# Weights made behind their gelu, single last batches and a norm by halves at the end of a retrieval layer

## The diff under test

A batch's weights are computed right behind the last product of the same batch (and that pick's routing step), instead of behind the next batch's first product. Picks 126 and 127 become batches of their own. The first half of the result has its own semaphore; the sum of squares is made by halves, VectorE multiplies each half by the gate row before the inverse root is known, and then scales by the root and adds x in one operation per half, each followed by its store.

```diff
-        BATCHES = NPICK // BATCH
+        BATCHES = NPICK // BATCH + 1
+
+        def picks(b):
+            if b >= BATCHES - 2:
+                return range(NPICK - BATCHES + b, NPICK - BATCHES + b + 1)
+            return range(b * BATCH, (b + 1) * BATCH)
+
+        last_picks = {picks(b)[-1]: b for b in range(BATCHES)}
...
@@ TensorE, add_rows
+                        if n == NPICK - 1 and h == 0:
+                            last.then_inc(f_half, 1)
...
@@ ScalarE, after the picks
             nc.scalar.activation(spare[:, 2:3], eps[:], ACT.Sqrt)
+            act.wait_ge(f_half, 1)
+            nc.scalar.activation(prod[:, 0:HALF], bank(F_BANKS), ACT.Square, accum_out=ssq[:, TT + 2:TT + 3]).then_inc(f_ssq, 1)
             act.wait_ge(f_mm, NPICK)
-            nc.scalar.activation(prod, banks(F_BANKS), ACT.Square, accum_out=ssq[:, TT + 2:TT + 3]).then_inc(f_ssq, 1)
+            nc.scalar.activation(prod[:, HALF:], bank(F_BANKS + 1), ACT.Square, accum_out=y_rest[:, 0:1]).then_inc(f_ssq, 1)
+            act.wait_ge(f_ssq, 2)
             act.wait_ge(f_ms, 1)
-            nc.scalar.activation(std[:, TT + 2:TT + 3], std[:, TT + 2:TT + 3], ACT.Sqrt).then_inc(f_std, 1)
+            nc.scalar.activation(std[:, TT + 2:TT + 3], y_rest[:, 0:1], ACT.Sqrt, bias=y_rest[:, 1:2],
+                                 scale=1.0 / D).then_inc(f_std, 1)
...
@@ VectorE
                 product(n)
-                if n % BATCH == 0 and n >= BATCH:
-                    weights(n // BATCH - 1)
                 if h + 2 < PH:
                     route_step(h + 2, i)
                 elif n == TOPK * (PH - 2) + 2:
                     gates(PH - 1)
-            weights(BATCHES - 1)
-
-            inverse(TT + 2, f_ssq, f_ms, f_std)
-            c.then_wait(v, nc.vector.scalar_tensor_tensor(work, banks(F_BANKS), rstd[:, TT + 2:TT + 3], row(3), ALU.mult,
-                                                          ALU.mult))
-            for h in range(NH):
-                cols = slice(h * HALF, (h + 1) * HALF)
-                nc.vector.tensor_tensor(x_own[:, cols], x_own[:, cols], work[:, cols], ALU.add).then_inc(out_done, 1)
+                if n in last_picks:
+                    weights(last_picks[n])
+
+            for half in range(NH):
+                cols = slice(half * HALF, (half + 1) * HALF)
+                v.wait_ge(f_ssq, half + 1)
+                if half == 0:
+                    nc.vector.tensor_scalar(y_rest[:, 1:2], ssq[:, TT + 2:TT + 3], 1.0 / D, EPS, ALU.mult,
+                                            ALU.add).then_inc(f_ms, 1)
+                c.up(nc.vector.tensor_tensor(work[:, cols], bank(F_BANKS + half), row(3)[:, cols], ALU.mult))
+            v.wait_ge(f_std, 1)
+            c.up(nc.vector.reciprocal(rstd[:, TT + 2:TT + 3], std[:, TT + 2:TT + 3]))
+            v.wait_ge(dve, c.n)
+            for half in range(NH):
+                cols = slice(half * HALF, (half + 1) * HALF)
+                nc.vector.scalar_tensor_tensor(x_own[:, cols], work[:, cols], rstd[:, TT + 2:TT + 3], x_own[:, cols],
+                                               ALU.mult, ALU.add).then_inc(out_done, 1)
```

More of the change, by code:

```diff
@@ L380, in build @@
         f_mm = sem("f_mm")
+        f_half = sem("f_half")
         f_ssq = sem("f_ssq")
@@ L777, in add_rows @@
             def add_rows(b):
-                for i in range(BATCH):
-                    n = b * BATCH + i
+                for n in picks(b):
                     pe.wait_ge(diag_done, n + 1)
@@ L982, in diagonals @@
                 act.wait_ge(weight_done, b + 1)
-                for n in range(b * BATCH, (b + 1) * BATCH):
+                for n in picks(b):
                     if n >= DIAGS:
@@ L989, in gelus @@
             def gelus(b):
-                cols = slice(b * BATCH, (b + 1) * BATCH)
-                act.wait_ge(dot_done, (b + 1) * BATCH)
+                cols = slice(picks(b)[0], picks(b)[-1] + 1)
+                act.wait_ge(dot_done, picks(b)[-1] + 1)
                 nc.scalar.activation(gelu[:, cols], dots[:, cols], ACT.Gelu_apprx_tanh).then_inc(gelu_done, 1)
@@ L1231, in row @@
                 return macc[:, which, :]
[L1233 to L1239, removed]
             v.wait_ge(gate_read, NH)
```

## What the kernel has to compute

```python
def peer_ffn(h, w_q, sub_keys, u_emb, v_emb):      # per token: 8 heads x 16 picks of 16384 experts
    ...                                            # idx, g: the picks and their softmax weights
    act = jax.nn.gelu(jnp.einsum("nd,nhkd->nhk", hc, u_emb[idx]))
    return jnp.einsum("nhk,nhkd->nd", g * act, v_emb[idx])

# in reference(), behind it; D = 1024
x_lat = x_lat + gt2 * rms_norm(f_lat, g_post_ffn[layer])
```

## The kernel as it stood

| | before |
|---|---|
| median of 3 runs | 635.67 us (635.27 to 639.32) |
| the profiled execution's own time | 635.52 us |
| its span in the profile (slowest core; cores 628.2 to 633.7) | 633.7 us |
| busy in the span: PE / DVE / ACT / POOL | 74% / 59% / 27% / 20% |
| software DMA queue (the gathers) | 134.23 MB, 62.5% of the DMA engines' time |

### Profiler output for the unedited kernel

How to read it: one execution, slowest core, us unless ns; L and a number is a source line. 1 busy time by engine, 2 the same in 40 slices (tenths; PEclk the granted TensorE clock), 3 DMA queues, 4 the chain that set the end, 5 groups by cost and what they waited for, 6 DMA issues and landing times.

```text
span 633.7 us, 5895 instructions; the slowest of 8 cores (628.2 to 633.7 us)
## 1 busy us (share of the span) xinstructions
PE 466.1 (74%) x1838; PEld 231.1 (36%) x1844; DVE 371.8 (59%) x989; ACT 169.5 (27%) x399; POOL 124.9 (20%) x139
## 2 busy tenths in 40 slices
PE   2468899998998656686767778768767667676774
PEld 0027655553554632242333334324322222222221
DVE  0059899986887865655545655555555554343443
ACT  1168542234524211311311311221131131111112
POOL 2000000000000332223322322233232323233200
PEclk9997999999999879898999988789888898889788
DMA  8993988496969899999999999999999999999991
GB/s 234 341 312 103 311 287 231 158 293 235 337 221 315 319 302 337 345 338 337 328 336 344 339 342 340 322 344 335 342 337 343 335 341 338 330 344 336 340 337 39
DMA packets 30433, 192.46 MB, mean 304 GB/s; under 512 B 3329, under 2 KB 3585, under 8 KB 9793
## 3 DMA queue, kind: packets, MB, share of 16 engines
q0 software_dynamic: 18432, 134.23, 62.5%
q1 hardware_dynamic: 11970, 57.86, 27.8%
HBM read 191.55 MB, written 0.52 MB: 303 GB/s over the span
## 4 chain that ended last, share of the span: by engine, by line
DMA 58%; DVE 17%; PE 13%; issue 6%; ACT 2%; SPq 2%; POOL 1%; DVEq 0%
DMA wide_reg<-in_peer_uv,idx 23%; DMA ada_reg<-in_peer_uv,idx 19%; DMA macc<-in_peer_uv,idx 9%; PE ps L786 8%; DMA wide_reg<-in_w_in_t 5%; DVE conv_reg L1138 5%; DVE macc L1124 4%; PE ps L577 2%; DMA ada_reg<-in_w_ada 2%; DVE wide_reg L1065 2%; DVE wide_reg L1087 1%; PE ps L673 1%; ACT conv_reg L986 1%; SPq L469 1%; SPq L477 1%
## 5 line engine op out<-in xcount | busy, mean ns | idle before, releaser
L1435 DVE CUSTOM_DVE_ANT_0 wide_reg<-wide_reg,ps 128x1024 f32<-128x1024 f32 x63 | 76.9, 1221 | 94.9 <-DMA wide_reg<-in_peer_uv,idx 94.9
L1041 POOL DMA_INDIRECT ada_reg<-in_peer_uv,idx x52 | 48.9, 941 | 320.7 <-DVE idx L1375 210.8
L1435 DVE CUSTOM_DVE_ANT_0 wide_reg<-ada_reg,ps 128x1024 f32<-128x1024 f32 x52 | 63.5, 1221 | 76.8 <-DMA ada_reg<-in_peer_uv,idx 76.8
L786 PE MATMUL ps<-wide_reg 128*128 128x512 f32 x132 | 67.2, 653 | 19.0 <-ACT wide_reg L986 19.0
L786 PE MATMUL ps<-ada_reg,conv_reg 128*128 128x512 f32 x112 | 58.7, 673 | 29.8 <-ACT conv_reg L986 29.8
L1041 POOL DMA_INDIRECT wide_reg<-in_peer_uv,idx x63 | 59.4, 944 | 104.8 <-PE ps L786 103.3
L786 PE MATMUL ps<-wide_reg,conv_reg 128*128 128x512 f32 x120 | 60.7, 649 | 18.7 <-ACT conv_reg L986 18.7
L786 PE MATMUL ps<-ada_reg,wide_reg 128*128 128x512 f32 x96 | 50.9, 678 | 21.4 <-ACT wide_reg L986 21.4
L577 PE MATMUL ps<-wide_reg 128*128 128x158 bf16 (+2 forms) x480 | 57.1, 282 | 6.1 <-DVE wide_reg L1087 4.2
L992 ACT ACTIVATE conv_reg<-conv_reg 128x2 f32<-128x2 f32 x64 | 13.0, 203 | 144.4 <-DVE conv_reg L1435 144.4
L786 PEld LDWEIGHTS ps<-wide_reg 128*128 128x128 f32 x132 | 27.0, 211 | 60.1 <-issue 31.2
(11 more groups left out here) (186 smaller groups left out, 547.5 us busy)
## 6 DMA issues: line engine op xcount, KB each, us to landing
ada_reg<-in_w_ada SPq DMA_DIRECT2D x20, 1024.0 KB, 8.8
wide_reg<-in_w_in_t SPq DMA_DIRECT2D x20, 512.0 KB, 6.7
wide_reg<-in_w_out SPq DMA_DIRECT2D x4, 1024.0 KB, 13.6
qkv_reg<-in_wq_t SPq DMA_DIRECT2D x4, 1024.0 KB, 25.4
slab_reg<-in_xs SPq DMA_DIRECT2D x6, 512.0 KB, 22.6
qkv_reg<-in_w_ada SPq DMA_DIRECT2D x3, 1024.0 KB, 21.9
slab_reg<-in_wq_t SPq DMA_DIRECT2D x3, 1024.0 KB, 17.1
slab_reg<-in_bias SPq DMA_DIRECT2D x5, 288.0 KB, 7.4
```

The source lines that it names most:

```text
L786: last = nc.tensor.matmul(bank(F_BANKS + h), diag[n % DIAGS], uv_buf[n % PAIR_BUFS][:, D + h * HALF:D + (h + 1) * HALF], start=(n == 0), s ...
L1041: pool.indirect_dma_start(uv_buf[n % PAIR_BUFS], None, io["peer_uv"], bass.IndirectOffsetOnAxis(ap=idx[:, n:n + 1], axis=0)).then_inc(uv_i ...
L1435: nc.vector.tensor_tensor_reduce(prod, uv_buf[n % PAIR_BUFS][:, 0:D], banks(Y_BANKS), 1.0, 0.0, ALU.mult, ALU.add, dots[:, n:n + 1]).then_ ...
```

## On the chip

Run time stayed within half a per cent, down by 0.49%.

| | before | after |
|---|---|---|
| median of the runs | 636.23 us (9 runs, 634.44 to 656.65) | 633.08 us (9 runs, 632.26 to 635.35) |
| ratio to before, 95% interval | | 0.9951 (0.9931 to 0.9971) |
| the profiled execution's own time | 635.52 us | 634.13 us |
| its span in the profile, slowest core | 633.7 us (cores 628.2 to 633.7) | 632.2 us (cores 624.2 to 632.2) |
| busy PE / DVE / ACT / POOL | 74% / 59% / 27% / 20% | 75% / 60% / 27% / 20% |

The change makes the kernel 0.49% faster, 3.1 us. The interval allows 1.8 to 4.4 us. The profiled execution of before took 635.52 us and that of after 634.13 us, but a single execution differs from the next by more than that: the verdict rests on the repeated runs.

The account below looks back on a forecast made before the run. The prediction took the gathers to bound the pick loop and put nothing in the sum for it; behind the last landing the last half operation ends at 627.4 instead of 631.0, so 635.7 - 3.6 = 632.1 us, range 629.6 to 634.6.

Parts of the forecast that it names:

- The gathers bound the loop, and earlier weights add nothing to the sum: Pick loop: one 1 MB pick takes about 3.06 us of DMA; buffers freed up to 3 us sooner only lengthen the queue.
- The reading of 322 to 345 GB/s in every slice of the loop but the last: Pick loop: DMA row of the page at 9 in all those slices, taken as the sign that gathers bound it.
- The one or two us that a longer queue might win by smoothing the gathers: Pick loop: a possible extra gain of one or two us beside the sum, if the longer queue smooths the gathers.
- TensorE would end 2.6 us sooner, with a gap ahead of pick 127: Behind the last landing: picks 124 to 126 go ahead, pick 127 starts near 622.2; TensorE ends near 624.0 instead of 626.6.
- ScalarE's table load then sets the end: After the last diagonal near 622.2: 1.28 us load and small Sqrt to 623.7, half squares to near 625.2; ScalarE is the limit.
- From TensorE's end 3.4 us to the last half operation, then the stores as before: Kernel's end: second half product to 625.85, reciprocal to 626.05, two 0.65 us half operations to 627.4 instead of 631.0; stores unchanged.
- A fall of TensorE's clock to its lower level would take 1.2 us back: In the new gap ahead of pick 127: its four matmuls would cost 1.8 us more, losing about 1.2 us of gain.
- The strongest way to the other side, VectorE's waits for the gelu delaying the routing: Pick loop: about 0.3 us, 64 times; if routing held back the gathers' indices, part would show, giving 638 us.

## Afterwards

### Why the prediction was right, and where its size was off

The main cause of the outcome: a fixed stretch of work is left after the last gather has landed, and the change shortens that stretch from 13.4 to 9.6 us on cores at full TensorE clock (from 13.4 to 10.2 us in the mean of all eight cores; that 3.2 us agrees with the measured 3.1 us). The tail is the time from the start of VectorE's product for pick 127, which starts as soon as the last gather has landed, to the end of the core's span. The parts, each the difference of two kernels' tails at full clock: the norm by halves 1.5 us (13.38 to 11.85), the weights made right behind their gelu 0.6 us (11.85 to 11.28), picks 126 and 127 as single batches 1.7 us (11.28 to 9.61). The middle one stands in the tails alone: in device time the kernels with and without it gained 2.2 and 2.0 us, which their intervals don't tell apart.

- *The gathers bound the loop, and earlier weights add nothing to the sum.* Right. With the weights of the first 116 picks put back behind the next batch's first product the kernel took 0.9953 of the time of before, the changed one 0.9951. The change only moved the median time of a gather from issue to landing from 22.1 to 23.2 us; the rate stayed at 338 GB/s at a DMA share of 0.99. The reading of 322 to 345 GB/s in every slice of the loop but the last overlooked its first full slice, at 302 GB/s; nothing hung on it. The one or two us that a longer queue might win by smoothing the gathers did not come: the loop shrank by 0.4 us, less than the 0.7 us between two profiles of the same loop. The Trainium skill, in "DMA: Bandwidth & Descriptors", section "Where 436 GB/s comes from", puts the limit of HBM per core near 358 GB/s; the 338 measured in this loop is 94% of that and so agrees with a loop that more buffers or earlier issues can't shorten.
- *TensorE would end 2.6 us sooner, with a gap ahead of pick 127.* Too much by 0.3 to 0.5 us. It put TensorE's end at 3.9 us behind the start of the last product; at full clock it was 4.13 to 4.37 us. The four matmuls of pick 127 took 1.98 to 2.00 us where they started from idle, and 1.8 us was assumed from a mean over 16. Where the last three landings were each about 2.5 us apart (core 0, for one) the picks queued up and there was no gap at all: 16 matmuls in a row, 7.15 us. The median of TensorE's end moved from 6.46 to 4.13 us, by 2.3 us, not 2.6. The miss cost the forecast little, as its sum ran through ScalarE and not through TensorE's end.
- *ScalarE's table load then sets the end.* Only in part: it is nearly a tie. On core 1 of the changed kernel the chain of waits, which leads back from the last instruction through whatever each one waited for, runs through the load:

```profile
618.20 1.28 ACT L1026
...
619.50 0.20 ACT spare L1026
619.70 0.58 ACT wide_reg L1028 x2
...
620.46 1.21 DVE qkv_reg L1464 x2
```

  On core 2 the chain runs through TensorE's last matmuls instead. At full clock the first square starts 3.5 us behind the last product's start because of the load, and the second at 4.17 to 4.41, right behind TensorE's end at 4.13 to 4.37. The Trainium skill, in "ScalarE: Activation LUTs", section "What ACT_TABLE_LOAD costs", gives 1283 ns for the load and about 1380 ns for a drain with it. The trace agrees with the first (1.28 us) and not with the second: the load starts 0.02 us behind the last diagonal and the next activation 0.01 us behind the load. The sum used the 1.28 us of the trace.
- *From TensorE's end 3.4 us to the last half operation, then the stores as before.* The end point was near, the way to it was not. The prediction's last half operation ended 7.3 us behind the last product's start; on cores at full clock it was 7.1 to 7.3 us. From TensorE's end to there it was 3.0 us, not 3.4, which made up for TensorE's later end. The stores then took 2.4 to 2.5 us to the end of the span, before and after, but 2.7 us on core 2 of before, from which the sum was read. So its tail came to 10.0 us against the measured 9.6. All its terms together gave 3.6 us, and at full clock 3.8 us were won.
- *A fall of TensorE's clock to its lower level would take 1.2 us back.* It was given as a condition beside the sum, and it came on three of eight cores, the slowest among them. There it hit the picks ahead, not pick 127 behind a gap: those cores' clock over the last picks was 0.79 to 0.81, their last 16 matmuls took 8.85 us instead of 7.15, and their tails were 10.7 to 11.4 us, 1.1 to 1.8 us above the 9.6 at full clock. In the loop of before, at a mean of 0.91, such spells already come and go, and the DMA share of 0.99 shows no cost of them there. Whether the change draws them to the last picks isn't settled: of the kernels with single last batches 9 of 24 cores had a clock below 1.00 there, of those with pairs 6 of 24.
- *The strongest way to the other side, VectorE's waits for the gelu delaying the routing.* It did not happen: the loop took 403.1 us after and 403.6 before, and two profiles of the same loop differ by 0.7 us.

The forecast of 632.1 us from 635.67 was a ratio of 0.9944; measured was 0.9951 with an interval of 0.9931 to 0.9971. The 0.5 us between them can't be resolved by the timing. The lower clock in the last picks may be its cause, as the slowest core of the profile won 2.65 us where a core at full clock won 3.8, but no run here shows it: the kernel with the first 116 picks' weights put back had one such core in its profile instead of three, and was not faster (0.9953).

### What to carry to other kernels

Where a loop is bound by transfers, as this one, shortening the chain from a landing to its result is worth something once, behind the last landing, and nothing per turn: measure the tail from the last landing to the end and change only the last turns. There, a batch that is useful in the loop holds back its first member: two picks in one batch cost 1.7 us at the end, about the time for the four matmuls of the pick that could have been through. Reductions and scalings that depend on a whole row can be cut so that only the last half and one scalar stand behind the last matmul (1.5 us of 6.9 here).

### What the runs showed of the hardware

- The same code shows tails of 9.55 and of 11.4 us on cores of one execution. About 0.3 us of that at most can be the spacing of the last landings (the five tails at full clock lie within 0.3 us of each other); the rest goes with the granted TensorE clock, 1.00 and 0.81 over the last picks. In the six profiles 15 of 48 cores were below 1.00 there. A spell at the lower clock did not cost anything where TensorE idled again before its last matmuls: with picks 126 and 127 as one batch, a core at 0.81 had a tail of 11.25 us and the cores at 1.00 had 11.28. So a tail that runs through TensorE can be longer on the slowest core, which sets the time, than the same tail read at full clock: the slowest core's tail fell by 2.65 us in the profiles, and a full-clock core's by 3.8.
- A deeper queue of 1 MB gathers did not change the rate: with medians of 21.0 and of 23.2 us from issue to landing, the loops took 403.6 and 403.1 us, at 338 GB/s each.
- Halves cost a little more in sum: the two half products from PSUM took 0.68 and 0.69 us, 1.37 us together, where one operation from PSUM over all 1,024 columns (another one, which also scales by the root) took 1.28 us. The two half scale-and-adds took 1.41 us from the first one's start to the second one's end, where the two half additions of before took 1.29 us.
